# Delta heads: the places of preparation and finishing among the steps of a scan

## The edit

Six tuples of places in `phase_gdn` get other numbers. Preparation moves to earlier places of a stage and finishing to later ones, on TensorE, ScalarE and VectorE. No instruction, buffer, bank, semaphore or size is changed; the order in which GpSimd and SyncE work is the same.

```diff
     PE_STEP, ACT_STEP, DVE_STEP = 6, 4, 6
-    PE_PREP = (1, 2, 5, 7, 8, 9, 10, 13, 15, 14, 17)
-    PE_FINISH = (9, 9, 12, 13, 13, 15, 16, 17, 19, 21, 22, 25, 25, 27, 29)
-    ACT_PREP = (4, 0, 2, 3, 7, 8, 8, 8, 11, 11, 12, 12, 12, 16)
-    ACT_FINISH = (3, 3, 3, 3, 6, 7, 7, 8, 9, 11, 16, 19, 19, 19)
-    DVE_PREP = (8, 8, 9, 11, 14, 14, 26)
-    DVE_FINISH = (1, 15, 17, 20, 20, 24)
+    PE_PREP = (0, 1, 2, 4, 5, 7, 8, 9, 11, 12, 14)
+    PE_FINISH = (15, 15, 16, 18, 18, 19, 21, 22, 22, 24, 24, 26, 26, 28, 28)
+    ACT_PREP = (0, 0, 1, 2, 3, 6, 8, 6, 8, 8, 9, 11, 11, 13)
+    ACT_FINISH = (8, 9, 9, 9, 10, 10, 11, 11, 12, 12, 17, 18, 19, 19)
+    DVE_PREP = (4, 6, 8, 9, 10, 12, 26)
+    DVE_FINISH = (8, 20, 21, 22, 24, 25)
```

## The program it belongs to

```python
def gated_delta_scan(q, k, v, g, beta):
    ...
    qc, kc, vc, gc, bc = chunks(q), chunks(k), chunks(v), chunks(g), chunks(beta)
    g_cs = jnp.cumsum(gc, axis=-1)
    decay = masked_exp_tril(g_cs)
    strict = jnp.tril(jnp.ones((cq, cq), bool), -1)
    k_beta = kc * bc[..., None]
    v_beta = vc * bc[..., None]
    lower = jnp.where(strict, jnp.einsum('nbhid,nbhjd->nbhij', k_beta, kc) * decay, 0.0)
    eye = jnp.eye(cq, dtype=lower.dtype)
    t_inv = lax.linalg.triangular_solve(lower + eye, jnp.broadcast_to(eye, lower.shape), left_side=True, lower=True, unit_diagonal=True)
    u = t_inv @ v_beta
    w = t_inv @ (k_beta * jnp.exp(g_cs)[..., None])
    qk = jnp.einsum('nbhid,nbhjd->nbhij', qc, kc) * decay
    ...
    def step(state, inp):
        u_i, w_i, qk_i, q_i, k_i, l_i = inp
        v_new = u_i - w_i @ state
        o_i = q_i @ state + qk_i @ v_new
        state = state * l_i[..., None, None] + jnp.swapaxes(k_i, -1, -2) @ v_new
        return state, o_i
```

## Where the time went without the edit

| what | value |
|---|---|
| median of 3 runs | 1470.78 us (1469.17 to 1471.89) |
| profiled execution: time, span of its slowest core (core 2) | 1471.69 us, 1470.0 us |
| spans of the eight cores | 1448.9 to 1470.0 us |
| granted TensorE clock, mean by core | 0.940 to 0.951 |
| TensorE, VectorE, ScalarE, GpSimd busy in the span | 89%, 60%, 47%, 37% |

### Profiler output for the unedited kernel

The page is one execution under the profiler, slowest core; times in us unless marked ns, Lnnn a source line. Parts: engine busy times, 40 slices in busy tenths (PEclk is TensorE's granted clock), DMA queues, the critical chain, the costliest instruction groups (busy, mean ns, idle before and its releaser), DMA issues. The chain is left out here.

```text
span 1470.0 us, 21416 instructions; the slowest of 8 cores (1448.9 to 1470.0 us)
## 1 busy us (share of the span) xinstructions
PE 1315.0 (89%) x7939; PEld 1186.5 (81%) x7939; DVE 876.8 (60%) x1704; ACT 690.3 (47%) x1290; POOL 537.5 (37%) x686
## 2 busy tenths in 40 slices
PE   7899889989989899668978889879999999797997
PEld 7899889989989888557867777769899988574785
DVE  3767969879698654546856456562222222525896
ACT  4464536657443566545655334223333332124784
POOL 0001323534423008787878403543555555000000
PEclk9999999999999999789999897989999999899899
DMA  8234253152412452323232105333333331392890
GB/s 255 96 103 141 80 140 116 55 161 77 140 58 69 129 176 66 92 60 64 59 74 45 25 1 214 108 141 140 115 120 138 117 141 58 128 354 70 295 371 27
DMA packets 124973, 177.15 MB, mean 121 GB/s; under 512 B 49974, under 2 KB 107990, under 8 KB 113734
## 3 DMA queue, kind: packets, MB, share of 16 engines
q1 hardware_dynamic: 78918, 153.44, 32.6%
q10 hardware_dynamic: 45952, 22.34, 5.2%
HBM read 154.35 MB, written 21.41 MB: 120 GB/s over the span
## 5 line engine op out<-in xcount | busy, mean ns | idle before, releaser
L1470 DVE SCALAR_TENSOR_TENSOR begun<-begun 128x128 f32<-128x128 f32 (+1 forms) x664 | 257.3, 456 | 34.5 <-ACT begun L1174 29.4
L111 PE MATMUL ps<-in_xh,in_wh 128*128 128x330 f32 (+3 forms) x752 | 251.2, 336 | 9.8 <-DVE in_wl L1298 9.8
L112 PE MATMUL ps<-in_xl,in_wh 128*128 128x330 f32 (+3 forms) x752 | 242.7, 325 | 0.0
L113 PE MATMUL ps<-in_xh,in_wl 128*128 128x330 f32 (+3 forms) x752 | 242.5, 324 | 0.0
L2606 DVE TENSOR_TENSOR xown<-xown_t 128x384 f32<-128x384 f32 x32 | 46.6, 1456 | 193.4 <-ACT xown_t L2516 193.3
L2304 POOL TENSOR_TENSOR l_wl<-raw,l_wh 128x2048 fp32r<-128x2048 f32 x26 | 122.5, 4715 | 105.8 <-ACT l_wh L2483 105.8
L111 PEld LDWEIGHTS ps<-in_xh,in_wh 128*128 128x128 f32 (+2 forms) x752 | 142.2, 189 | 10.6 <-DVE in_wl L1298 9.8
L112 PEld LDWEIGHTS ps<-in_xl,in_wh 128*128 128x128 f32 (+2 forms) x752 | 142.3, 189 | 0.8
L113 PEld LDWEIGHTS ps<-in_xh,in_wl 128*128 128x128 f32 (+2 forms) x752 | 141.6, 188 | 0.3
L440 POOL TENSOR_TENSOR begun<-begun,gd_tmp 88x126 f32<-88x126 f32 (+22 forms) x217 | 94.1, 434 | 17.0
L437 POOL TENSOR_TENSOR gd_tmp<-begun 88x126 f32<-88x126 f32 (+22 forms) x217 | 87.1, 402 | 17.0
(11 more groups left out here) (400 smaller groups left out, 3258.3 us busy)
## 6 DMA issues: line engine op xcount, KB each, us to landing
l_w<-arg_w SPq DMA_DIRECT2D x16, 2048.0 KB, 12.1
raw<-arg_w_in SPq DMA_DIRECT2D x25, 1024.0 KB, 6.7
raw<-arg_w SPq DMA_DIRECT2D x21, 1024.0 KB, 4.9
scr<-begun ACTq DMA_DIRECT2D x52, 256.0 KB, 2.3
l_raw<-arg_w SPq DMA_DIRECT2D x11, 1024.0 KB, 5.0
xt<-rows SPq DMA_DIRECT2D x8, 768.0 KB, 9.2
raw<-arg_w_out SPq DMA_DIRECT2D x6, 1024.0 KB, 5.4
xt<-scr SPq DMA_DIRECT2D x11, 512.0 KB, 5.1
```

The lines of the kernel that those rows point to most:

```text
L111: pe.matmul(out, wh, xh, start=first, stop=False)
L112: pe.matmul(out, wh, xl, start=False, stop=False)
L113: return pe.matmul(out, wl, xh, start=False, stop=last)
L1470: ins = dve.scalar_tensor_tensor(out=out, in0=src, scalar=weight(v, j), in1=out, op0=ALU.mult, op1=ALU.add)
```

## A guess before measuring

The prediction took GpSimd's chain of triangular inverses to bound the delta heads' stages; -7 us from its waits for blocks and -3 us at the end made -10 us, so 1461 us, range 1453 to 1469 us.

## Measured

About level: a run takes 0.30% more time than it did.

The changed kernel takes 1476.01 us (median of 12 runs) and the kernel before 1471.34 us (median of 12 runs taken beside them); the ratio is 1.0030, with a 95% interval of 1.0017 to 1.0043. It is slower by about 4.4 us (0.0030 times 1471 us). Some executions of every kernel here run several per cent longer, most with the cores of one die at a lower granted clock, and the ratios, and all times from the experiments on, leave those out.

What follows compares the result with a forecast made beforehand.

Steps and rivals of the forecast that it cites:

- GpSimd's chain of inverses: Delta heads' triangular inverses, one head after another on GpSimd, bound the stretch: GpSimd busy 29.22 of 34 us.
- GpSimd's own 7.2 us of waiting for blocks: Two GpSimd waits for a head's diagonal blocks should vanish with blocks at place 13, not 16: about -7 us.
- the sum: Delta heads' stages: -7 us from GpSimd's waits for blocks and -3 us at the end, -10 us together.
- about 3 us would be gained at the end: At the last inverses, about one more scan step passes before the 6.62 us wait: -3 us.
- The other side: Slower outcome: preparation and finishing stall in hand-offs, six delta stages 3 us longer, less 10 us gained, 1479 us; chance 0.07.

## Afterwards

### Why the prediction was wrong

**The main cause.** The change made a delta stage of TensorE, ScalarE and VectorE longer than one head's substitution on GpSimd, which takes 32 to 34 us in the changed kernel. Of stages 4 to 7 of the kernel before, the one with the shortest wait for inverses (1.34 us on ScalarE) took 29.8 us, with TensorE busy for 29.12 us; after the change stages 4 to 7 took 37 to 38 us, with TensorE idle for 5.9 us and busy for 31.3 us of each on average. Halving GpSimd's substitution shows which side sets the pace: the kernel before shortened its delta phase from 293.1 to 256.8 us, the changed one only from 300.3 to 299.1 us. The time that used to be spent waiting for inverses was turned into waits between the three engines.

**That GpSimd's chain of inverses bounds the kernel before: right.** The same run shows it, with stages of 29 to 30 us once GpSimd has half the work.

**That GpSimd's own 7.2 us of waiting for blocks would vanish, -7 us: wrong, and this is the step that failed.** The places said that the blocks leave ScalarE earlier in a stage (13 of 20 instead of 16). But a place is a position in an order and not a time. The stage around it stretched, so the blocks came later on the clock: the slowest core's GpSimd waited 12.7 us instead of 7.2 us, and the last substitution began 208.6 us into the phase instead of 199.9 us (medians of the cores). Stages 4 to 7 took 148.9 us instead of 137.0 us, so that +11.9 us stand where the sum had -7 us. The sum took for granted that the three engines' own stage would stay shorter than a head on GpSimd in any order. That length was a property of the order: the same instructions took 29.8 us in one order and 37 to 38 us in the other.

**Why the old order was the faster one** is likely, but not shown. In it, preparation of one head and finishing of another, two chains that each go TensorE, ScalarE or VectorE, and back, were set between each other's steps and could cover each other's hand-offs. After the change they share no place on TensorE (preparation 0 to 14, finishing 15 to 28; before, 1 to 17 and 9 to 29). That they share none can't be all of it: with preparation alone moved they still share places 9 to 14, and the stages were as long.

**Which half did it: either.** With preparation alone moved, a late stage took 36 to 38 us, with finishing alone moved 36 us, each with 6.2 us of idle TensorE and no wait for inverses. In whole, moving preparation alone was the worst (1.0101 times the kernel before, interval 1.0009 to 1.0194): waits for inverses of 10.69 and 10.75 us stayed in the second and the last stage that finish a head, and GpSimd waited 18.6 us for blocks. Moving finishing alone changed nothing that can be measured (1.0011, interval 0.9970 to 1.0051). Which neighbours matter isn't settled: easing three of the largest waits of the changed kernel (0.85 to 1.15 us each) left the stages where they were, and new waits of up to 1.5 us stood elsewhere. With ScalarE's copies of the inverses put ahead of the new head's second diagonal copy, stages 3 to 7 took 174.8 us instead of 182.9 us in the traces, GpSimd waited 4.4 us at most, and the phase took 289.8 us, 3.3 us less than before the change. So most of the waits that the forecast wanted gone did go there; but the trace is from another chip, and the whole kernel's 0.9970 times the time before (interval 0.9923 to 1.0018) can't be told from no difference.

**That about 3 us would be gained at the end: right in direction, too small.** Stages 8 and 9, which have no preparation to interleave, went from 61.6 to 54.8 us. With finishing alone moved they gained 6.2 us, so it is mostly the later places of finishing, behind a scan step, that give it: the wait of 6.62 us for the last inverses disappears, and so does one of 7.37 us in the stage ahead, which the sum had not counted.

**What the sum left out: the first stages.** The first one has preparation and finishing but no scan. Before, its two chains ran between each other; set one behind the other they took 34.1 us instead of 26.9 us. Most of this came back in the next stage, where a wait of 13.04 us for inverses had stood, 39.0 us becoming 33.6 us. The two together cost 1.7 us.

**The other side had been named** (a stage that outgrows GpSimd's 34 us by 3 us, in six stages, less the 10 us gained: 1479 us) and given too small a chance. It came about, and at about its size: stages of 37 us, 3 us longer than the average before, in four of them rather than six, and with 6.8 us gained, all at the end, rather than 10 us. The kernel took 1476.01 us.

TensorE's busy time itself was longer with the same instructions: 29.1 us of a 29.8 us stage before, 31.3 us of a 37.2 us stage after, at a granted clock of 1.00 and of 0.91 to 0.95. That is 2.2 of the 7.4 us between the two; it is no cost of the change alone, as the kernel before had stages with 31.57 and 31.30 us busy at 0.91 too. The Trainium skill, "Perfetto Trace Analysis", in the note ahead of its section "Sequencer Loop", calls matmul busy time a bad metric of how close a kernel is to roofline. These rows agree in so far as the busy time of the same matmuls moved by 2.2 us from one stage to another.

### What to carry to other kernels

- In a loop that is pipelined over several engines, the time of a stage that waits for no other engine's long chain can hang on its order as much as on its work: 29.8 us and 37 to 38 us here, with the same instructions. Before moving pieces, ask what covers each hand-off now, and count what is left in its neighbourhood after the move; count the first and last rounds, where parts of the loop are missing, by themselves, and each together with its neighbour, as a wait there can swallow a loss.
- Work freed from a wait is a gain only down to the next limit. Halving the suspected limiter in both kernels tells in two runs where that limit is: here the phase lost 36 us in the kernel before and 1 us in the changed one.
- The half of a change that helps the end (here 6 to 7 us for later finishing) can be hidden by the loss elsewhere; a table by stage shows both, the total neither.

### What the runs showed of the hardware

A small instruction of GpSimd took six times its usual time beside a large one of VectorE. In the kernel before, GpSimd (first fence) and VectorE (second) near 729 us:

```profile
728.15 0.26 POOL L437 TENSOR_TENSOR gd_tmp<-begun 88x45 f32<-88x45 f32 x1
728.49 0.30 POOL L440 TENSOR_TENSOR begun<-begun,gd_tmp 88x45 f32<-88x45 f32 x1
728.87 1.64 POOL L437 TENSOR_TENSOR gd_tmp<-begun 88x30 f32<-88x30 f32 x1
730.59 0.25 POOL L440 TENSOR_TENSOR begun<-begun,gd_tmp 88x30 f32<-88x30 f32 x1
```

```profile
728.80 1.61 DVE L1965 TENSOR_TENSOR gd_m<-begun,gd_mask 128x1408 f32<-128x1408 f32 x1
```

The 88x30 product takes 1.64 us while VectorE multiplies two operands of SBUF, and ends 0.1 us after it; the larger 88x45 one takes 0.26 us, and so does another 88x30 one at 664.75 us. At 725.41 us an 88x70 product takes 1.31 us beside a VectorE product of 1.23 us. The Trainium skill, "SBUF — State Buffer", section "SBUF: two separate sides", has this as an exclusive lock on ports that the two engines share, by which a GpSimd instruction that reads SBUF is blocked against a VectorE one with two SBUF inputs. The trace agrees in this place; no run here removed the VectorE instruction.

Also unexpected was how much room stood behind GpSimd: with half of its substitution the kernel before fell by 43 us (1465.8 to 1422.9 us), where 29 us had been expected.
